# Who subtracts: the residue of the expert tables' pieces on VectorE alone from the seventh panel on

## The diff under test

```diff
 HALF_SPLIT = 5
 POOL_FIRST = 4
-POOL_MORE = 8
 HI_RING = 5
...
     if q < 2 * S_CONVOUT or 2 * S_U <= q < 2 * S_U + 4 * HALF_SPLIT + POOL_FIRST:
         return "pool"
-    if q >= 2 * S_V:
-        return "pool" if q % 4 == 1 else "dve"
-    return "pool" if q % 2 == 1 or (q >= 2 * S_U + 4 * SEL_PANEL and q % POOL_MORE == 0) else "dve"
+    return "pool" if q % 2 == 1 and q < 2 * S_U else "dve"
```

## What the kernel has to compute

```
q  = (xb @ w_q)                      # 8 heads, two halves of 128
sc = q . sub_keys                    # 128 keys for each half
s1, i1 = top_k(sc[:, :, 0], 16);  s2, i2 = top_k(sc[:, :, 1], 16)
top_s, pos = top_k(s1[:, None] + s2[None, :], 16)     # 16 of 256 pairs
idx = i1 * 128 + i2 at pos;  g = softmax(top_s)
act = gelu(u_tab[idx] . xb) * g
out = sum over heads and picks of act * v_tab[idx]
```

## The kernel as it stood

| | |
|---|---|
| median of 3 runs | 866.64 us (863.52 to 872.83) |
| span of the profiled execution | 865.4 us on core 7, 865.3 us on core 2, 848.4 to 857.4 us on the other six |
| what lies around the span, by the median | 1.2 us |
| busy share on core 2 | DVE 87%, PE 84%, ACT 56%, POOL 50% |
| DMA | 189.92 MB read, 220 GB/s over the span |
| subtractions of pieces (line 419), core 2 | 144 on POOL, mean 2,608 ns; 158 on DVE, mean 1,890 ns |
| costliest groups of DVE after that, core 2 | line 1548, 256 of 532 ns; line 1546, 128 of 539 ns |

### Profiler output for the unedited kernel

One profiled execution on the slowest core, in us unless ns is written; L12 is line 12 of the kernel. 1 busy time (PEld: TensorE's weight loads), 2 busy tenths in 40 slices (PEclk: granted clock), 3 DMA queues, 4 the chain that ended last, 5 costly groups with the idle time before them and its releaser, 6 DMA issues.

```text
span 865.3 us, 9470 instructions; the slowest of 8 cores (848.4 to 865.4 us)
## 1 busy us (share of the span) xinstructions
PE 724.5 (84%) x3316; PEld 590.2 (68%) x3316; DVE 752.3 (87%) x1190; ACT 484.4 (56%) x603; POOL 433.6 (50%) x176
## 2 busy tenths in 40 slices
PE   5996694999997899677877777677699999999995
PEld 5996674788885676455756565556588888677774
DVE  2879699554668899999699999999996999999996
ACT  2436554543945864545555556555565666666663
POOL 2364986510365796865555555455443334333331
PEclk9887686789998999887677778867788889999999
DMA  8988571200259888775745465455579999999891
GB/s 264 336 285 234 177 235 57 97 1 1 99 183 302 281 284 290 262 242 195 242 155 190 173 205 200 161 184 198 189 219 317 341 308 306 314 312 302 316 311 64
DMA packets 28639, 191.05 MB, mean 221 GB/s; under 512 B 3336, under 2 KB 3592, under 8 KB 6960
## 3 DMA queue, kind: packets, MB, share of 16 engines
q1 hardware_dynamic: 28592, 190.45, 66.2%
HBM read 189.92 MB, written 0.52 MB: 220 GB/s over the span
## 4 chain that ended last, share of the span: by engine, by line
DVE 68%; PE 14%; ACT 5%; issue 4%; DMA 4%; POOL 4%; SPq 1%; DVEq 0%; ACTq 0%
DVE rest_part L419 25%; DVE hot L1548 13%; DVE hot L1546 7%; DVE conv L1263 6%; DMA wkv<-wkv 2%; PE ps L539 2%; POOL xall_lo L1174 2%; PE ps L534 2%; PE ps L535 2%; DVE a_lo L1564 2%; DVE weighed L1558 2%; PE ps L566 2%; PE ps L568 2%; PE ps L567 2%; ACT hi_part L911 2%
## 5 line engine op out<-in xcount | busy, mean ns | idle before, releaser
L419 POOL TENSOR_TENSOR rest_part<-ring,hi_part 128x1024 fp32r<-128x1024 f32 x144 | 372.7, 2608 | 354.0 <-ACT hi_part L911 353.9
L911 ACT ACTIVATE hi_part<-ring 128x1024 fp32r<-128x1024 f32 x302 | 298.8, 1051 | 44.1 <-PE ps L539 23.4
L419 DVE TENSOR_TENSOR rest_part<-ring,hi_part 128x1024 fp32r<-128x1024 f32 x158 | 294.6, 1890 | 16.2 <-ACT hi_part L911 15.7
L1548 DVE TENSOR_SCALAR hot<-iota,selT 128x128 f16<-128x128 f16 x256 | 126.2, 532 | 0.0
L534 PE MATMUL ps<-hi_part,x_hi 128*128 128x512 f32 x268 | 125.7, 469 | 0.1
L535 PE MATMUL ps<-hi_part,x_lo 128*128 128x512 f32 x268 | 120.7, 450 | 0.0
L539 PE MATMUL ps<-rest_part,x_hi 128*128 128x512 f32 x268 | 98.2, 452 | 21.4 <-DVE rest_part L419 19.6
L534 PE MATMUL ps<-hi_part,a_hi 128*128 128x512 f32 x256 | 107.2, 419 | 0.0
L535 PE MATMUL ps<-hi_part,a_lo 128*128 128x512 f32 x256 | 104.2, 407 | 0.0
L539 PE MATMUL ps<-rest_part,a_hi 128*128 128x512 f32 x256 | 85.2, 416 | 12.0 <-DVE rest_part L419 12.0
L539 PEld LDWEIGHTS ps<-rest_part,x_hi 128*128 128x128 f32 x268 | 59.3, 226 | 40.5 <-DVE rest_part L419 24.1
(11 more groups left out here) (250 smaller groups left out, 1116.3 us busy)
## 6 DMA issues: line engine op xcount, KB each, us to landing
ring<-utab SPq DMA_DIRECT2D x64, 1024.0 KB, 5.7
ring<-vtab SPq DMA_DIRECT2D x64, 1024.0 KB, 6.9
ring<-wfront SPq DMA_DIRECT2D x35, 1024.0 KB, 9.1
xall<-xall SPq DMA_DIRECT2D x8, 512.0 KB, 20.2
xtok<-xtok SPq DMA_DIRECT2D x8, 512.0 KB, 8.3
wkv<-wkv SPq DMA_DIRECT2D x1, 1280.0 KB, 21.5
ring<-wfront SPq DMA_DIRECT2D x2, 512.0 KB, 8.6
wq<-wq SPq DMA_DIRECT2D x1, 1024.0 KB, 17.5
```

Source lines behind the costliest of these rows:

```text
L419: eng.tensor_tensor(rest_part[place], ring[place], hi_place(q), ALU.subtract).then_inc(S["lo_" + lo_engine(q)], 1)
L911: fn(hi_place(q), ring[:, s % RING, q % 2], ACT.Copy).then_inc(S["hi_ready"], 1)
L1548: ins = dv.tensor_scalar(hot1[:, i % 2, part, t, :], iota16[:], selT[:, 0, tok:tok + 1], selT[:, 2 + part, tok:tok + 1], ALU.is_equal, ALU ...
```

## On the chip

New time over old: 0.9169, so faster.

The changed kernel takes 796.77 us (median of 4 runs, 792.07 to 800.92) against 867.01 us: a ratio of 0.9169, 95% interval 0.9104 to 0.9234. The forecast was 806 us in a range of 790 to 823. The profiled execution took 800.92 us, its slowest core 799.1; the lines of the file have moved up by 3, so that line 419 is now 416, 1546 is 1543, 1548 is 1545, 1558 is 1555 and 1564 is 1561.

A forecast was written before the change was run, and what follows sets the result against it. The prediction took VectorE, stalled by GpSimd's subtractions, as the bound in the gate stage and on slow cores in the `v` stage. 865.4 - 9 - 42 - 9.5 = 804.9 us, with 1.2 around it 806; range 790 to 823.

The forecast's parts named there:

- The mechanism: VectorE stands still during GpSimd's subtractions; moving a piece costs it 1.14 us and frees 2.1 us where it was busy.
- Rival 2: Everywhere: long VectorE instructions have another cause and stay, so moved pieces free nothing; 963 us, chance 0.05 including unseen waits.
- To the first one-hot: From the selection to the first one-hot, pieces 96 to 123: 9 us gained.
- my three parts: Before the first one-hot: 2.1 us under the last selections, 6.2 from piece 96 to 410.49, 1 up to 423.88.
- The eight long instructions: VectorE instructions between pieces 96 and 114, each about 2.1 us over their like; 16.5 us of stall expected to go.
- The gate stage: First one-hot to first `weigh`: VectorE stays the bound, 167.0 us of work plus 4 of allowance against 213.2; 42 us gained.
- the 4 us of coupling: Gate stage: allowance of 0.2 us per panel for VectorE's in-order queue waiting on other engines; possible span 0 to 20 us.
- Rival 1: Gate stage: engines take turns and TensorE's clock drops, one more microsecond per panel; 822 us, chance 0.15.
- the single pair: `v` stage before: overlapping GpSimd and VectorE subtractions, VectorE's taking 3.43 us against a median of 1.21; stall read as 2.22.
- The `v` stage: VectorE leaves the path; 18 panels at 6.83 us, 14 at 6.29, net 211 against 220.5: 9.5 us gained.
- rival 4: `v` stage at 6.29 us per panel throughout and no wait in the gate stage; 795 us, chance 0.13.
- Rival 3: `v` stage at clock 0.81 to its end, 219 us against 211; 814 us, chance 0.17.

The follow-up runs named there:

- e3: Changed kernel plus 60 useless two-input subtractions on GpSimd at about the old places, all real subtractions staying on VectorE; 885.45 us, ratio 1.0219.
- e5: Changed kernel, but only the first half of each slot of the second table is loaded and used for both pieces; 784.85 and 788.88 us.
- e1: Against the changed kernel, only the first table's 62 pieces move to VectorE; the second table keeps one piece in four on GpSimd; 808.38 us, ratio 0.9322.
- e9: Changed kernel with half the pieces of all first-table panels to 30 multiplied whole, without rounding or subtraction; 755.3 to 759.9 us, ratio 0.8704.
- e8: Changed kernel with half the pieces multiplied whole in panels to 11 and every second panel from 12 to 30; 762.1 and 769.0 us, ratio 0.8804.
- the execution of 814.5 us: One execution in the repeat of the changed kernel, left out of the ratios, with mean clocks of 0.82 to 0.83 on cores 0 to 3.

## Looking back

### Why the prediction was right, and where it was not

**The mechanism** held where it was tested: VectorE stands still while GpSimd's instruction runs, the stall goes with the piece, and VectorE pays 1.14 us. Rival 2 (nothing from the stalls, 963 us) fell with e3: the long instructions come back with useless work on GpSimd.

**To the first one-hot**: 9 us predicted, 9.4 measured on core 7. The agreement is partly luck: one of my three parts, 2.1 us under the last selection, lies ahead of `positions`, where the later beginning hid it, so 7.2 were predicted for this stretch, and on other cores it gave as little as 2. The eight long instructions are gone.

**The gate stage**: 171 us predicted, 164.3 measured. Two terms of the sum were off. I counted the pieces 124 to 201; pieces 200 and 201 come after the first two calls of `weigh`, so it is 76 pieces, of which GpSimd had 47. With them the sum is 78.1 + 76 x 1.14 = 164.7 us. So nothing is left for the 4 us of coupling, the second term: VectorE is busy 164 of 164 us. TensorE still waits for one-hot rows, 15 us in 145, but that costs VectorE nothing. Rival 1 did not come. On the side of before, the stall comes out at (213.2 - 78.1 - 33.1) / 47 = 2.17 us, nearer still to the 2.22 of the single pair.

**The `v` stage** is the step that was mis-sized most: 211 us predicted net, with 18 of 32 panels at a clock of 0.81; measured 203.9, all of it at 1.00, as in rival 4. 32 x 6.29 + 3 = 204 was the right sum. The bound that I named for the full clock, the transfers at 337 GB/s, is confirmed by e5. What was wrong was to carry over the clock of core 0 from before and to make it longer. In both profiles of the changed kernel no core had 0.81 in that stage. Of the profiles of e1 to e9 three had some: die 0 for most of the stage in e1, two cores for about 50 us in e3 and in e8. What sets it stays open: the changed kernel itself shows it ahead of that stage in different stretches and on different cores from one execution to the next.

**What I did not have**: on the two cores that ended last, `positions` began 6.3 and 11.3 us later than before, ahead of nearly all of the change. In the profiled execution, which is also the slowest of the four with 800.9 us, this cancelled part of the 14 us that gate and `v` stage gave beyond the forecast. The median of 796.8 lies 9 us below the forecast of 806.

**Rival 3** did not come in a profile of the changed kernel: TensorE was busy 99.1 of 100 us at a clock of 1.00. Whether it came in the execution of 814.5 us, which has no trace, stays open. The Trainium skill, "TensorE: Matmul & The Clock Gate", Part 1, says that the lower level of 13/16 comes once three cores of a die run dense matmuls and is held while they last. The traces of the changed kernel do not agree: all eight cores had this load, 98.9 to 99.6 us busy of 100, at 1.00.

### What to carry to other kernels

Where VectorE and GpSimd both work on SBUF, compare the median with the mean of VectorE's small instructions: a mean of twice the median, with a maximum as long as a GpSimd instruction, was here a stall that the profile books as busy time. A piece of work on GpSimd is free for VectorE only where VectorE idles meanwhile, or runs an instruction that GpSimd does not stop; where VectorE was busy in the gate stage, it cost 2.2 us to be spared 1.14. After such a change look at once for the new bound, because it was close: 0.4 us a panel in one stage, and in the other VectorE's own work, part of which TensorE could take over for another 38 us.

### What the runs showed of the hardware

- The exclusion works both ways. A GpSimd copy with one input of 1.05 us stops an fp16 instruction of VectorE with one input (0.24 us becomes 1.09), and four subtractions in a row on VectorE stretched a GpSimd subtraction of 1.90 us to 3.05, and a copy of 1.05 to 5.68, which is their 4.63 and its own 1.05.
- GpSimd needed 1.05 us for a copy of 128 x 1,024 float32, 1.90 for a subtraction of an array from itself, and 2.4 to 2.5 for the difference of two arrays.
- VectorE's line 1558, with one input from PSUM, took 0.69 us at most inside GpSimd's subtractions, 30 times of 30.
- The granted clock of 0.81 came in stretches that began and ended with TensorE as busy as before, and not on all cores of a die at a time: in the profile of before, core 4 had it from 640 to 740 us with TensorE full while core 6 ran at 1.00, and in e3 core 2 went from 1.00 to 0.81 at about 830 us, TensorE busy 60 of 60 us ahead of it and 28 of 28 behind, while cores 0 and 1 stayed at 1.00.
